# Attention block boundary: latent outputs copied in halves by ScalarE and VectorE, side work moved up by one unit, last squares moved behind the row sum

**Profiler page.** The page is one execution under the profiler, slowest core; times in us unless marked ns, Lnnn a source line. Parts: engine busy times, 40 slices in busy tenths (PEclk is TensorE's granted clock), DMA queues, the critical chain, the costliest instruction groups (busy, mean ns, idle before and its releaser), DMA issues.

```text
span 617.4 us, 11796 instructions; the slowest of 8 cores (611.6 to 617.4 us)
## 1 busy us (share of the span) xinstructions
PE 525.4 (85%) x3722; PEld 257.0 (42%) x3754; DVE 400.6 (65%) x539; ACT 375.1 (61%) x598; POOL 74.3 (12%) x71
## 2 busy tenths in 40 slices
PE   0139968899989999997998989989898997998995
PEld 0134434444445445443453434435344452543442
DVE  2233691756485386264876997979497685876846
ACT  3125676964764764463657666776678576575653
POOL 1434400800410500510000000000000000000000
PEclk9999978989999999999899989999899898998998
DMA  8999945160140100047951243111302012130224
GB/s 225 340 323 346 341 83 137 21 142 1 19 137 0 19 1 2 0 53 112 184 166 35 70 137 102 71 69 52 121 8 96 36 70 69 36 137 36 102 70 170
DMA packets 20057, 63.88 MB, mean 103 GB/s; under 512 B 4512, under 2 KB 5408, under 8 KB 17952
## 3 DMA queue, kind: packets, MB, share of 16 engines
q1 hardware_dynamic: 15264, 57.11, 27.6%
q0 software_dynamic: 4736, 6.03, 7.2%
HBM read 58.29 MB, written 10.88 MB: 112 GB/s over the span
## 4 chain that ended last, share of the span: by engine, by line
PE 61%; DVE 12%; issue 10%; ACT 8%; DMA 5%; POOL 2%; SPq 0%; DVEq 0%; ACTq 0%; POOLq 0%
PE p_A L659 11%; PE p_A L470 8%; PE p_M L659 7%; PE p_O L659 7%; PE p_O L470 4%; DVE s_accD L1480 4%; DMA s_sgb<-w_ada 3%; ACT s_PT L1073 3%; PE p_A L479 2%; PE p_O L760 2%; PE p_M L506 2%; POOL s_sga L1548 2%; DVE s_xn L1148 2%; DMA s_QpT<-w_ada 2%; PE p_M L760 1%
## 5 line engine op out<-in xcount | busy, mean ns | idle before, releaser
L1073 ACT ACTIVATE s_PT<-p_A 128x1024 bf16<-128x1024 f32 x160 | 163.0, 1023 | 72.7 <-PE p_A L660 57.8
L1480 DVE TENSOR_TENSOR s_accD<-s_accD,s_PT 128x1024 f32<-128x1024 f32 x126 | 154.1, 1223 | 47.1 <-ACT s_PT L1073 40.6
L659 PE MATMUL p_A<-s_QpT,s_ckvT 64*128 64x512 bf16 x320 | 116.7, 379 | 6.3 <-ACT s_PT L1073 3.8
L660 PE MATMUL p_A<-s_QpT,s_ckvT 64*128 64x512 bf16 x320 | 117.2, 381 | 0.0
L659 PEld LDWEIGHTS p_A<-s_QpT,s_ckvT 64*128 64x128 bf16 x320 | 29.9, 93 | 63.9 <-issue 53.8
L659 PE MATMUL p_O<-s_PT,s_ckv_tok 64*128 64x512 bf16 x160 | 48.9, 382 | 0.3 <-DVE s_yres L1449 0.3
L660 PE MATMUL p_O<-s_PT,s_ckv_tok 64*128 64x512 bf16 x160 | 48.9, 382 | 0.0
L660 PE MATMUL p_A<-s_QrR,s_KrT 64*128 64x512 bf16 x128 | 48.7, 381 | 0.0
L659 PE MATMUL p_A<-s_QrR,s_KrT 64*128 64x512 bf16 x128 | 48.6, 380 | 0.0
L1222 DVE TENSOR_REDUCE s_ss<-s_sga 128x4 f32<-128x512 f32 x20 | 13.6, 684 | 53.2 <-POOL s_sga L1548 53.2
L660 PE MATMUL p_M<-s_PT,s_ckv_tok 64*128 64x512 bf16 x156 | 46.8, 376 | 0.0
(11 more groups left out here) (341 smaller groups left out, 1198.3 us busy)
## 6 DMA issues: line engine op xcount, KB each, us to landing
s_xres<-xs SPq DMA_DIRECT2D x15, 512.0 KB, 3.3
ys<-s_yres SPq DMA_DIRECT2D x12, 512.0 KB, 2.6
s_xin<-xs SPq DMA_DIRECT2D x8, 512.0 KB, 5.6
s_wo_st<-w_o SPq DMA_DIRECT2D x8, 512.0 KB, 5.2
s_xin<-xp SPq DMA_DIRECT2D x4, 512.0 KB, 8.7
s_QpT<-w_ada SPq DMA_DIRECT2D x2, 1024.0 KB, 11.1
s_aout<-w_ada SPq DMA_DIRECT2D x2, 1024.0 KB, 15.2
s_sgb<-w_ada SPq DMA_DIRECT2D x2, 1024.0 KB, 20.1
```

Source lines behind the costliest of these rows:

```text
L659: pe.matmul(out_lo, lhsT=lhs_lo, rhs=rhs_lo, start=start, stop=stop, skip_group_check=True)
L660: return pe.matmul(out_hi, lhsT=lhs_hi, rhs=rhs_hi, start=start, stop=stop, skip_group_check=True)
L1073: act.activation(out=PT[U % NPT][:, :], in_=psA[U % 2][:, :], func=AF.Exp).then_inc(a_exp, 1)
L1480: dve.tensor_tensor(out=ad[:, :], in0=ad[:, :], in1=PT[U % NPT][:, :], op=ALU.add).then_inc(v_acc, 1)
```

**Starting point.**

| | before |
|---|---|
| median of 3 runs | 619.04 us |
| the profiled execution | 619.04 us, span 617.4 us on its slowest core (core 0) |
| spans of the 8 cores | 611.6 to 617.4 us |
| PE / DVE / ACT busy | 525.4 / 400.6 / 375.1 us (85 / 65 / 61 % of the span) |
| block period in the attention stage, by the first copies of latent outputs at 475.32 and 512.71 us | 37.4 us |
| PE busy in 363 to 401, 401 to 440, 440 to 478, 478 to 517 us | 34.60, 35.30, 34.42, 35.88 us |
| idle time of PE before the row sums (L760) of the seven block boundaries | 13.5 us: 9.9 put down to ACT L1050, 3.6 to DVE L1480 |

**Task.**

```python
s = jnp.concatenate(logits, axis=-1).astype(jnp.float32) * ATTN_SCALE
p = jax.nn.softmax(s, axis=-1).astype(v_all.dtype)
return jnp.einsum('bhqk,bkhv->bqhv', p, v_all)
...
y = jnp.concatenate([a_out, attn * jax.nn.silu(g_b)], axis=-1) @ w_o
return x + gate * y
...
y_sample = _rmsnorm(xs, final_g)
```

**Patch.** The copy of a latent output is split: ScalarE copies the first 512 columns after its exponential k0 - 1, VectorE the other 512 ahead of its addition of unit k0, and TensorE waits for both where it waited for ScalarE's second copy. rsum, rln, vup, rex and vmix move up by one unit, and so do the rows of blocks with two rows; in the blocks with three rows the rows stay at k0 + 5. The squares of a block's last row are done after ScalarE's exponential k0 + 2 of the next block (before: k0, or k0 + 1 for the first rows); this is behind rln in its program. The root follows the squares in the same unit, where it came a unit later. The last latent output (block 7) is still copied by ScalarE in two halves.

```diff
     for pb in range(1, 8):
         k0 = 20 * pb + 2
-        put("act", k0, "oca", pb - 1, 0)
-        put("act", k0 + 1, "oca", pb - 1, 1)
-        put("pe", k0 + 2, "rsum", pb - 1)
-        put("act", k0 + 2, "rln", pb - 1)
-        put("mid", k0 + 4, "vup", pb - 1, 0)
-        put("pe", k0 + 4, "vup", pb - 1, 1)
-        put("dve", k0 + 4, "vup", pb - 1)
-        put("act", k0 + 4, "rex", pb - 1)
-        put("dve", k0 + 6, "vmix", pb - 1)
+        put("act", k0 - 1, "oca", pb - 1)
+        put("dve", k0, "oca", pb - 1)
+        put("pe", k0 + 1, "rsum", pb - 1)
+        put("act", k0 + 1, "rln", pb - 1)
+        put("mid", k0 + 3, "vup", pb - 1, 0)
+        put("pe", k0 + 3, "vup", pb - 1, 1)
+        put("dve", k0 + 3, "vup", pb - 1)
+        put("act", k0 + 3, "rex", pb - 1)
+        put("dve", k0 + 5, "vmix", pb - 1)
         rows = ROWS_OF[pb]
         for n, r in enumerate(rows):
-            groups, first = (FOUR, min(k0 + 5 + 5 * n, 156)) if len(rows) == 3 else (SIX, k0 + 6 + 7 * n)
+            groups, first = (FOUR, min(k0 + 5 + 5 * n, 156)) if len(rows) == 3 else (SIX, k0 + 5 + 7 * n)
             for m, (ph, kcs) in enumerate(groups):
                 put("pe", first + m, "prod", ("row", r), ph, kcs)
             last = first + len(groups) - 1
             put("dve", last, "row", r)
             if r < 15:
-                last += r < 4
+                last = k0 + 20 if r == rows[-1] else last + (r < 4)
                 put("act", last + 2, "ysq", r)
-                put("act", last + 3, "yrs", r)
+                put("act", last + 2, "yrs", r)
                 put("dve", last + 4, "yfin", r)
...
                 if pb > 0:
-                    pe.wait_ge(a_oc, 2 * pb)
+                    pe.wait_ge(a_oc, pb)
+                    pe.wait_ge(v_oc, pb)
...
                     if pb > 1:
-                        pe.wait_ge(a_oc, 2 * (pb - 1))
+                        pe.wait_ge(a_oc, pb - 1)
+                        pe.wait_ge(v_oc, pb - 1)
...
-                pe.wait_ge(a_oc, 15 + hh)
+                pe.wait_ge(a_oc, 8 + hh)
...
-                        oca(*step[1:])
+                        oca(step[1], 0)
...
+                elif kind == "oca":
+                    pb = step[1]
+                    dve.wait_ge(e_pv, 20 * (pb + 1))
+                    if pb > 0:
+                        dve.wait_ge(M_full, m_seen(("vup", pb - 1)))
+                    dve.tensor_copy(out=o_sb[:, 512:1024], in_=vbuf[pb % 2][:, 512:1024]).then_inc(v_oc, 1)
```

**Outcome.** New time over old: 0.9859, so faster.

The changed kernel takes 610.47 us (median), 0.9859 of the time before (95% interval 0.9838 to 0.988).

A forecast was written before the change was run, and what follows sets the result against it. TensorE was taken to set the attention stage's pace, except when waiting for ScalarE's copy at block boundaries. Earlier row sums were to win 7.7 us over seven boundaries, all on the path: 611.6 us, 8 in 10 between 608.5 and 615.5.

The forecast's parts named there:

- 1.7 us won at each of the last four boundaries.: At attention block boundaries, the row sum starts near 475.2 rather than 478.0 and one iteration follows it, winning 1.7 us each.
- The sum: Over the block boundaries: 1.7 us at each of the last four, 0.8 at second and third, 0.1 at first: 7.7 us.
- About 1.1 us of new waiting, paid for by values and rows that no longer wait 1.4 us.: Behind the row sum, TensorE waits about 1.1 us anew; values and rows not waiting 1.4 us for VectorE's multiplication offset it.
- The 3.7 us that ScalarE idled during the row sum: At the row sum, ScalarE's 3.7 us of idle stays idle, with squares and root (about 1.7 us) coming after it.
- About 0.65 us, half of a full-width operation: At a block boundary, VectorE's half copy, the last thing awaited, follows the addition and should take about 0.65 us.
- the 3.6 us of idle put down to the running sum: Before the seven row sums, 3.6 of TensorE's 13.5 us idle was taken as the same wait for ScalarE's copy.
- The way to the other side: ScalarE's bunched work behind the row sum starves TensorE 3 us per boundary; net loss seven times 0.5 us, about 622.5; slower 0.06.

**Why the forecast time held and its reasoning did not.**

The prediction said 611.6 us (608.5 to 615.5), and the changed kernel takes 610.47 us. The size came out near by luck: almost all of it is from something that the prediction did not add up.

**The main cause.** At six of the seven block boundaries of the kernel before, TensorE waits 1.8 to 2.4 us for ScalarE's second half copy of the latent output, and at three to five of them on each core its granted clock then falls from 1.00 to 0.50 (2.4 to 1.2 GHz) in the row sum that follows. Each such stretch costs 1.69 us, by cores that waited equally long and differ only in the clock. The change shortens the idle to 0.8 to 1.5 us, and the clock stays at 1.00 from 320 to 590 us on all cores. The proof: with the schedule of before left as it is and its idle filled with matmuls that add zero, the kernel takes 611.09 us, and the attention stage of core 0 falls from 297.95 to 289.57 us. The changed kernel's stage takes 289.00 us. So 8.4 us are the clock's, and 0.6 us are left for everything that the change does at full clock (0.4 and 0.5 us on cores 1 and 7). The Trainium skill says in "TensorE: Matmul & The Clock Gate", part 1 on the HAM clock gate, that "the default state is throttled, and activity releases the throttle", with 1.2 and 2.4 GHz as the two states. The trace agrees: 0.50 and 1.00 are its only levels, and a slice that holds a change shows a mixture.

**"1.7 us won at each of the last four boundaries."** This is the step that failed. The prediction took a row sum that starts earlier as time won, 7.7 us over the seven boundaries. With the clock at 1.00 in both, that is, against the kernel before with its idle filled, the change wins 0.6 us of the stage. Single intervals go both ways: from the fourth row sum to the fifth it is 35.40 us with the idle filled and 35.68 us after, from the second to the third 36.45 against 37.21 us, and from the sixth to the seventh 39.88 against 38.88 us. The earlier start was real (idle before the seven row sums 13.5 us before, 6.9 us after), but it moved behind the row sum: the waits for exponentials rose from 3.8 to 13.1 us.

**The sum.** As it is worded, 1.7 us at each of four boundaries, 0.8 at the second and third and 0.1 at the first, it gives 8.5 us; 7.7 us come out only if 0.8 is for the second and third together. And 619.04 - 7.7 is 611.3 us, not 611.6. Neither slip matters beside the step that failed.

**"About 1.1 us of new waiting, paid for by values and rows that no longer wait 1.4 us."** The new waiting was somewhat undersized, 9.3 us over seven boundaries, or 1.3 each. The payment was badly oversized: in the kernel before, only two of the seven boundaries had a 1.4 us wait for VectorE's multiplication, 2.8 us in all, and not the 7 x 1.4 that the sentence needed. With the last squares put back ahead of the row sum, where ScalarE idles 2.6 us in the changed kernel, the waits for exponentials fall to 4.4 us and the time to 607.62 us. The squares' move thus costs the changed kernel about 3 us, as its stage shows (289.00 against 285.86 us). The 3.7 us that ScalarE idled during the row sum, and that the prediction took to stay, were long because that row sum ran at half clock; with the clock at 1.00 they are 2.3 us in the kernel with the idle filled and 2.6 us after the change.

**VectorE's half copy.** "About 0.65 us, half of a full-width operation" was right: 0.68 us. The wait for the copy, which 1.7 us less would make 0.5 us at the fifth boundary (2.24 before), is 0.85 us at each of the last four. That the 3.6 us of idle put down to the running sum are this wait too was right: at the second boundary the copy ended at 366.44 us and the row sum started 0.25 us later, as it did 0.28 us behind the copy at the fifth.

**What the prediction read past.** The core whose rows it used had the clock at 0.50 in the very row sum it looked at: 478.03 to 482.22, 4.2 us, for work that takes 2.8 us at full clock in the kernel with the idle filled. The slices of the page before showed the clock below full speed in six of the last twenty, and the spans of the eight cores, 611.6 to 617.4 us with mean clocks from 0.982 down to 0.968, showed that identical programs differed by the clock. A reader of those rows would have put the clock into the sum as a term of its own.

**The way to the other side**, ScalarE's bunch behind the row sum starving TensorE by 3 us per boundary, had the mechanism right and the size wrong: the new waiting is 1.3 us per boundary.

**What stays open.** Why the clock falls at some boundaries and not at others. It is not the length of the idle alone. Before, core 0 fell at the second boundary after 1.77 us of idle, and core 1 did not at the fourth after 2.21 us, nor did any core of before at the first after 0.89 us. With VectorE's copy later, 2.3 to 2.8 us at every boundary brought only one or two falls per core. The moment of the fall against the row sum also differs from core to core: at the fifth boundary before it came 1.30 us behind the row sum's start on core 0, 0.97 us on core 1 and 0.41 us on core 7, after equal waits of 2.24 to 2.25 us. The Trainium skill says in the same section of "TensorE: Matmul & The Clock Gate" that the window over which the gate watches the engine is free-running, and that one kernel can so get another number of slow matmuls at its start from run to run. Equal waits with unequal clocks and unequal moments agree with that, but no run here shifts that window on purpose, so it is not shown to be the cause.

**What to carry to other kernels.**

A wait of TensorE of about 2 us that recurs at every stage boundary can cost its own length and now and then another 1.7 us at half clock behind it. That happened at 31 of the 48 waits of 1.8 to 2.4 us before the change (six boundaries, eight cores), and at 14 of 56 waits of 2.3 to 2.8 us with VectorE's copy one addition later. Before counting what a shorter wait brings, look at the granted clock around it, core by core, and take durations from a core and a boundary at full clock. Where work is moved off the way of a wait, put it into time in which its engine idles: squares behind the row sum cost 3 us more, over seven boundaries, than ahead of its logarithm.

**What the runs showed of the hardware that was not expected.**

- TensorE's clock fell to 0.50 after idles of only 1.8 to 2.4 us in the kernel before, for 3 to 4 us at a time, and in no run at a row sum after an idle of 1.5 us or less. It fell in the last 0.6 us of the idle or in the first 1.5 us behind it, so that most of the low stretch lay on the row sum, which at the fifth boundary of core 0 took 4.2 instead of 2.8 us.
- Matmuls with an all-zero weight tile, which change no result, kept the clock at 1.00 as real ones do: three at the first and eight at each later boundary won 8 us (619.06 to 611.09 us).
- The spread of the cores came from the clock: with five low stretches they span 615.9 to 617.4 us before, with four 614.7 us, with three 611.6 to 613.0 us. After, without one, all eight lie within 1.3 us.
